# Feed-forward token split over two PSUM banks: 512 and 64 columns in place of 288 and 288

## The chip, the cores and the metric

The kernel runs on one core of a Trainium2 chip. Its time is the device time of one execution in microseconds; the figure quoted for a kernel is the median of several executions.

## The reference

The program computes one step of a decoder with two layers. It has 512 prompt tokens and 8 x 8 sample tokens, 576 in all, of 1024 channels. Each layer is a half-step feed-forward block, a mixer (three branches: short convolution, RWKV-7, differential attention, merged by gates) and a second half-step feed-forward block. The change touches the feed-forward blocks alone, four in all:

```python
def swiglu(h, w_gate, w_up, w_down):
    return (jax.nn.silu(h @ w_gate) * (h @ w_up)) @ w_down

x = x + 0.5 * swiglu(rms_norm(x, W['ffn1_norm'][l]), W['ffn1_w_gate'][l], W['ffn1_w_up'][l], W['ffn1_w_down'][l])
```

The hidden width D_FF is 2816, and all arrays are float32.

## The kernel before, in words

Activations lie with channels on the 128 partitions and the 576 tokens (NT) along the free axis: `x` is 128 x 8 x 576. Every dense product is done in a split form: a float32 number is held as a high part and a low part, both of type float32r, and three products stand for one (high x high, high x low, low x high). For the weights these parts are `whi` and `wlo` (ScalarE copies `raw` into `whi` at L279, VectorE subtracts into `wlo` at L283); for the activations `h_hi` and `h_lo`, and for the hidden layer `ffn_a_hi` and `ffn_a_lo`.

`products` (L286 to L302) issues one unit of work on TensorE (PE): one block of 128 output channels. For each chunk of 128 contraction rows (8 chunks for gate and up, 6 or 5 for the two parts of a down product) and for each of two halves of the tokens it issues three matmuls at L299, L300 and L301. Each matmul has its own load of 128 x 128 weights (PEld in the profile). A half is `NH` = 288 tokens, and its sums lie in a PSUM bank of its own: `dense0` and `dense1` (`self.D`) are two banks each, and each half fills the first 288 of the 512 columns of a bank.

A feed-forward stage (`ffn`, L456) begins with an RMS norm, which also writes h_lo chunk by chunk (L445). Then, twice (the hidden width is done in two halves of `HF` = 11 blocks), it runs 11 times a gate unit into `dense0` and an up unit into `dense1`, and then 8 down blocks, alternating between `dense0` and `dense1`. So a stage has 2 x (11 x 2 x 8 + 8 x 11) = 528 chunks and 3168 matmuls.

The banks are emptied as follows. After a gate unit, ScalarE takes Silu of both banks of `dense0` in one instruction (L518). After an up unit, VectorE multiplies both banks of `dense1` by it in one instruction (L545) into `ffn_prod`; ScalarE copies that to `ffn_a_hi` (L522), VectorE subtracts for `ffn_a_lo` (L548). After a down block, VectorE adds half of both banks to `x` in one instruction (L559). Semaphores order all this: `mm_done` counts finished units, `evac` counts emptied banks, `part_lo` counts written rows of `ffn_a_lo`, and PE waits for these and for `w_split`, the count of split weights. `chase` (L365) interleaves the splitting of the next unit's weights with these evacuations on ScalarE and VectorE.

The other stages with dense products (projections, merge) call `products` too, with the same halves.

Of the kernel before, what the change touches and what calls it, by code (L numbers as in the profile page):

```python
# [29 lines left out]
ALU = mybir.AluOpType  # L30
ACT = mybir.ActivationFunctionType
AX = mybir.AxisListType
ds = bass.ds
# [8 lines left out]
TP, NB, TS = 512, 8, 8  # L42
NS = NB * TS
NT = TP + NS
NH = NT // 2
# [125 lines left out]
class Core:  # L171
# [111 lines left out]
        dve.tensor_tensor(self.wlo[s][:], self.raw[s][:], self.whi[s][:].bitcast(F32), ALU.subtract)\  # L283
           .then_inc(self.w_split, 1)

    def products(self, pe, k, s, hi, lo, out, bank_use=None, first=True, last=True, ready=None):  # L286

        pe.wait_ge(self.w_split, 2 * k + s + 3)
        if bank_use is not None:
            pe.wait_ge(self.evac[bank_use[0]], bank_use[1])  # L290
        chunks = hi.shape[1]
        for c in range(chunks):
            if ready is not None:
                ready(c)
            w_hi, w_lo = self.whi[s][:, c, :], self.wlo[s][:, c, :]
            for half in range(2):
                t = slice(half * NH, (half + 1) * NH)
                o = out[:, half, 0:NH]
                pe.matmul(o, w_hi, hi[:, c, t], start=(first and c == 0), stop=False)  # L299
                pe.matmul(o, w_hi, lo[:, c, t], start=False, stop=False)  # L300
                mm = pe.matmul(o, w_lo, hi[:, c, t], start=False, stop=(last and c == chunks - 1))  # L301
        mm.then_inc(self.mm_done, 1)  # L302
# [153 lines left out]
    def ffn(self, l, which):  # L456
        nc, io, ev = self.nc, self.io, self.evac
        tile = self.region(which, self.r0)
        self.norm_tiles(tile)
        a_hi, a_lo = tile("a_hi", [P, HF, NT], F32R), tile("a_lo", [P, HF, NT], F32R)  # L460
        gate, prod = tile("gate", [P, NT]), tile("prod", [P, NT])
        wg = io[which + "_w_gate"].rearrange("l (c p) n -> p (l c) n", p=P)
        wu = io[which + "_w_up"].rearrange("l (c p) n -> p (l c) n", p=P)
        wd = io[which + "_w_down"].rearrange("l (c p) n -> p (l c) n", p=P)
        v0 = VEC[which + "_norm"][0]
        vec = self.vec[:, v0:v0 + KD]
        A, V, Q = (self.steps(s, which + n) for s, n in
                   ((self.act_steps, "A"), (self.dve_steps, "V"), (self.pe_steps, "Q")))
        KS = (HF + 1) // 2
        PAIRS = HF + KD  # L470
        pair = [h * PAIRS for h in range(2)]
        used = [h * (HF + KD // 2) for h in range(2)]

        with nc.Block() as block:
            @block.gpsimd
            def _(pool):
                self.credits(pool)

            @block.sync
            def _(sp):  # L480
                for h in range(2):
                    with sp.Fori(0, HF) as f:
                        for s, w in enumerate((wg, wu)):
                            self.load_w(sp, f + pair[h], s, w[:, ds(l * KD, KD), ds((f + h * HF) * P, P)])
                    with sp.Fori(0, KD) as c:
                        for s, (a, n) in enumerate(((0, KS), (KS, HF - KS))):
                            self.load_w(sp, c + (pair[h] + HF), s, wd[:, ds(l * KF + (h * HF + a), n), ds(c * P, P)])

            @block.tensor
            def _(pe):  # L490
                self.norm_pe(pe, V, Q)
                for h in range(2):
                    with pe.Fori(0, HF) as f:
                        for s in range(2):
                            self.products(pe, f + pair[h], s, self.h_hi, self.h_lo, self.D[s], (s, f + (used[h] + 1)),
                                          ready=(lambda c: V.wait(pe, f"hlo{c}")) if h == s == 0 else None)
                    with pe.Fori(0, KD // 2) as c:
                        for u in range(2):
                            k = c * 2 + (pair[h] + HF + u)
                            out, use = self.D[u], (u, c + (used[h] + HF + 1))  # L500
                            for s, r in enumerate((slice(0, KS), slice(KS, HF))):
                                def there(c, a=h * HF + r.start):
                                    pe.wait_ge(self.part_lo, a + c + 2)
                                self.products(pe, k, s, a_hi[:, r], a_lo[:, r], out, use if s == 0 else None,
                                              first=(s == 0), last=(s == 1), ready=there if u == 0 else None)

            @block.scalar
            def _(act):
                self.norm_act(act, A, V, Q, split=True)
                self.h_act(act, A, V)  # L510
                act.preload_act_table_set("silu_and_others")

                def silu_and_high(h):
                    def finish(f, j, _, s):
                        if s == 0:
                            act.wait_ge(self.mm_done, f * 2 + (2 * pair[h] + 3))
                            act.wait_ge(ev[1], f + (used[h] + 1))
                            act.activation(gate[:].rearrange("p (a t) -> p a t", a=2), self.D[0][:, :, 0:NH], ACT.Silu)\  # L518
                               .then_inc(ev[0], 1)
                            return  # L520
                        act.wait_ge(ev[1], f + (used[h] + 2))
                        act.activation(a_hi[:, ds(f, 1), :].rearrange("p a t -> p (a t)"), prod[:], ACT.Copy)\  # L522
                           .then_inc(self.part_hi, 1)
                    return finish
                none = lambda i, j, c, s: None
                self.chase(act, lambda k, s: self.split_hi(act, k, s),
                           [(HF, 1, silu_and_high(0)), (KD, 2, none), (HF, 1, silu_and_high(1)), (KD, 2, none)],
                           begun=True)

            @block.vector  # L530
            def _(dve):
                if which == "ffn1":
                    dve.tensor_copy(self.vec[:], self.vec_all[:, ds(l, 1), 0:NVEC].rearrange("p a n -> p (a n)"))
                    dve.tensor_copy(self.nlam[:], self.neg_lam[:, ds(l, 1)])
                    V.did(dve.tensor_copy(self.one_li[:], self.lam_init[:, ds(l + L, 1)]))
                self.h_dve(dve, A, V, vec)

                def times_up(h):
                    def finish(f, j, _, s):
                        if s == 0:  # L540
                            return
                        dve.wait_ge(self.mm_done, f * 2 + (2 * pair[h] + 4))
                        dve.wait_ge(ev[0], f + (used[h] + 2))
                        dve.wait_ge(self.part_lo, f + (h * HF + 1))
                        dve.tensor_tensor(prod[:].rearrange("p (a t) -> p a t", a=2), self.D[1][:, :, 0:NH],  # L545
                                          gate[:].rearrange("p (a t) -> p a t", a=2), ALU.mult).then_inc(ev[1], 1)
                        dve.wait_ge(self.part_hi, f + (h * HF + 1))
                        dve.tensor_tensor(a_lo[:, ds(f, 1), :].rearrange("p a t -> p (a t)"), prod[:],  # L548
                                          a_hi[:, ds(f, 1), :].rearrange("p a t -> p (a t)").bitcast(F32),
                                          ALU.subtract).then_inc(self.part_lo, 1)  # L550
                    return finish

                def add_down(h):
                    def finish(c, u, _, s):
                        if s == 0:
                            return
                        dve.wait_ge(self.mm_done, c * 2 + (2 * (pair[h] + HF) + 4))
                        xs = self.x[:, ds(c, 1), :].rearrange("p a (b t) -> p (a b) t", b=2)
                        dve.scalar_tensor_tensor(xs, self.D[u][:, :, 0:NH], 0.5, xs, ALU.mult, ALU.add)\  # L559
                           .then_inc(ev[u], 1)  # L560
                    return finish
                self.chase(dve, lambda k, s: self.split_lo(dve, k, s),
                           [(HF, 1, times_up(0)), (KD, 2, add_down(0)), (HF, 1, times_up(1)), (KD, 2, add_down(1))],
                           begun=True)
# [1565 lines left out]
```

## Time and profile before

| | before |
|---|---|
| runs | 4200.07, 4207.09, 4210.77 us; median 4207.09 us |
| profiled execution | 4204.36 us, span 4202.6 us |
| mean granted TensorE clock | 0.932 |
| PE, PEld busy | 3703.1 us (88%), 3472.7 us (83%) |
| DVE, ACT, POOL busy | 1590.4 us (38%), 1175.0 us (28%), 367.3 us (9%) |
| feed-forward stages | four stretches with 425.5 us of busy PE each |

PE is TensorE's matmuls, PEld its weight loads, which overlap the matmuls; DVE is VectorE, ACT ScalarE, POOL GpSimd. Matmuls are pipelined: a matmul's row is longer than the distance to the next one's start, and this distance is what a stream of them costs. A granted clock of 1.00 is 2.4 GHz, 0.50 is 1.2 GHz. A plain float32 matmul stands in the trace as two instructions.

### The profile page before, as it was taken

How to read it: one execution, taken by the hardware profiler on the slowest of the kernel's cores; microseconds unless marked ns; L12 is line 12 of the kernel's file. 1: busy time of each engine (PE TensorE's matmuls, PEld its weight loads, DVE VectorE, ACT ScalarE, POOL GpSimd, SP SyncE). 2: the span in 40 equal slices, each digit the busy share in tenths (PEclk: the TensorE clock that was granted, in tenths of full speed). 3: DMA queues.
4: the chain of work that ended last, by engine and by line, in shares of the span. 5: the costliest groups of instructions: out<-in, count | busy, mean ns of one | idle time of the engine just before them, and what ended most of it. 6: DMA issues, size and time to landing. Idle time of an engine off the chain costs nothing. (4 is left out here: it accounts for less than half of the span.)

```text
span 4202.6 us, 81529 instructions
## 1 busy us (share of the span) xinstructions
PE 3703.1 (88%) x32956; PEld 3472.7 (83%) x32956; DVE 1590.4 (38%) x2280; ACT 1175.0 (28%) x1829; POOL 367.3 (9%) x598
## 2 busy tenths in 40 slices
PE   6999898788889867999989998986898897789997
PEld 5999897657777767999989998975586786689997
DVE  4333424323434445332343334252244443443333
ACT  2222222232323322222232222132323333222222
POOL 0000003300223200000000000051003330000000
PEclk9999999878998989999999999997799998899998
DMA  2232322372111132222222323234521112322222
GB/s 75 78 88 77 90 80 90 113 242 80 48 40 33 52 107 77 80 80 85 65 76 76 89 76 91 65 111 157 189 71 50 38 36 91 90 65 79 86 77 66
DMA packets 524943, 352.88 MB, mean 84 GB/s; under 512 B 33314, under 2 KB 474573, under 8 KB 523955
## 3 DMA queue, kind: packets, MB, share of 16 engines
q1 hardware_dynamic: 503214, 342.64, 27.0%
q10 hardware_dynamic: 21508, 7.28, 0.7%
q8 instruction: 142, 2.33, 0.2%
q14 instruction: 79, 0.64, 0.1%
HBM read 321.34 MB, written 28.51 MB: 83 GB/s over the span
## 5 line engine op out<-in xcount | busy, mean ns | idle before, releaser
L299 PE MATMUL dense<-h_hi,whi 128*128 128x288 f32 x4032 | 1204.5, 299 | 65.3 <-DVE h_lo L445 58.5
L300 PE MATMUL dense<-h_lo,whi 128*128 128x288 f32 x4032 | 1195.9, 297 | 0.0
L301 PE MATMUL dense<-h_hi,wlo 128*128 128x288 f32 x4032 | 1191.6, 296 | 0.0
L283 DVE TENSOR_TENSOR wlo<-raw,whi 128x1024 fp32r<-128x1024 f32 x444 | 543.5, 1225 | 1541.8 <-ACT whi L279 1541.8
L279 ACT ACTIVATE whi<-raw 128x1024 fp32r<-128x1024 f32 x444 | 468.8, 1060 | 1546.4 <-PE dense L301 1533.8
L299 PEld LDWEIGHTS dense<-h_hi,whi 128*128 128x128 f32 x4032 | 761.6, 189 | 73.4 <-issue 60.2
L301 PEld LDWEIGHTS dense<-h_hi,wlo 128*128 128x128 f32 x4032 | 765.7, 190 | 0.0
L300 PEld LDWEIGHTS dense<-h_lo,whi 128*128 128x128 f32 x4032 | 763.7, 189 | 0.0
L299 PE MATMUL dense<-ffn_a_hi,whi 128*128 128x288 f32 x1408 | 416.8, 296 | 0.0
L300 PE MATMUL dense<-ffn_a_lo,whi 128*128 128x288 f32 x1408 | 415.4, 295 | 0.0
L301 PE MATMUL dense<-ffn_a_hi,wlo 128*128 128x288 f32 x1408 | 413.9, 294 | 0.0
L301 PEld LDWEIGHTS dense<-ffn_a_hi,wlo 128*128 128x128 f32 x1408 | 265.2, 188 | 0.0
L300 PEld LDWEIGHTS dense<-ffn_a_lo,whi 128*128 128x128 f32 x1408 | 264.4, 188 | 0.0
L299 PEld LDWEIGHTS dense<-ffn_a_hi,whi 128*128 128x128 f32 x1408 | 263.8, 187 | 0.0
L331 PE MATMUL dense<-h_hi,whi 128*128 128x288 f32 x768 | 261.5, 341 | 0.0
L299 PE MATMUL dense<-y_hi,whi 128*128 128x288 f32 x384 | 130.7, 340 | 115.9 <-DVE merge_acc L1978 86.0
L332 PE MATMUL dense<-h_lo,whi 128*128 128x288 f32 x768 | 229.5, 299 | 0.0
L333 PE MATMUL dense<-h_hi,wlo 128*128 128x288 f32 x768 | 229.1, 298 | 0.0
L269 POOL MEMSET junk<- 128x1 f32 x104 | 4.3, 98 | 2549.8 <-POOLq L262 2549.8
L299 PEld LDWEIGHTS dense<-y_hi,whi 128*128 128x128 f32 x384 | 86.0, 224 | 122.5 <-DVE wlo L283 118.2
L331 PEld LDWEIGHTS dense<-h_hi,whi 128*128 128x128 f32 x768 | 146.9, 191 | 22.8 <-issue 7.9
L1103 PE MATMUL extra<-ident,page 128*128 128x128 f32 x512 | 98.7, 350 | 67.5 <-DMA page<-in_cache_k_dram 49.1
(342 smaller groups left out, 4978.9 us busy)
## 6 DMA issues: line engine op xcount, KB each, us to landing
raw<-in_w_in_dram SPq DMA_DIRECT2D x124, 512.0 KB, 3.9
raw<-in_ffn_w_gate_dram SPq DMA_DIRECT2D x88, 512.0 KB, 3.8
raw<-in_ffn_w_up_dram SPq DMA_DIRECT2D x88, 512.0 KB, 3.8
page<-in_cache_k_dram SPq DMA_DIRECT2D x128, 256.0 KB, 3.5
page<-in_cache_v_dram SPq DMA_DIRECT2D x128, 256.0 KB, 4.6
raw<-in_ffn_w_down_dram SPq DMA_DIRECT2D x64, 384.0 KB, 3.3
raw<-in_ffn_w_down_dram SPq DMA_DIRECT2D x64, 320.0 KB, 3.2
merge_gate<-gates_scratch SPq DMA_DIRECT2D x16, 864.0 KB, 5.1
```

What stands on the lines that cost most here:

```text
L269: pool.memset(self.junk[:, i:i + 1], 0.0).then_inc(s, n)
L279: act.activation(self.whi[s][:], self.raw[s][:], ACT.Copy).then_inc(self.w_hi, 1)
L283: dve.tensor_tensor(self.wlo[s][:], self.raw[s][:], self.whi[s][:].bitcast(F32), ALU.subtract)\
L299: pe.matmul(o, w_hi, hi[:, c, t], start=(first and c == 0), stop=False)
L300: pe.matmul(o, w_hi, lo[:, c, t], start=False, stop=False)
L301: mm = pe.matmul(o, w_lo, hi[:, c, t], start=False, stop=(last and c == chunks - 1))
L331: pe.matmul(o, w_hi, self.h_hi[:, c, t], start=(c == 0), stop=False)
L332: pe.matmul(o, w_hi, self.h_lo[:, c, t], start=False, stop=False)
L333: mm = pe.matmul(o, w_lo, self.h_hi[:, c, t], start=False, stop=(c == KD - 1))
L1103: tr = pe.transpose(self.E[n % 2][:, 0, j * P:(j + 1) * P], kp[s][hf * 4 + j][:, c * P:(c + 1) * P], self.ident[:])
```

## The change

`products` takes a list of token ranges. Its default is the two halves as before; the feed-forward stage hands it 0 to 512 and 512 to 576. The first bank of a pair then holds 512 columns, the second 64. Since the two ranges are no longer of one length, each evacuation in the stage becomes two instructions, one for each bank, and the semaphore is raised by the second. The other stages keep 288 and 288.

```diff
     def products(self, pe, k, s, hi, lo, out, bank_use=None, first=True, last=True, ready=None,
+                 tokens=(slice(0, NH), slice(NH, NT))):
...
-            for half in range(2):
-                t = slice(half * NH, (half + 1) * NH)
-                o = out[:, half, 0:NH]
+            for half, t in enumerate(tokens):
+                o = out[:, half, 0:t.stop - t.start]
                 pe.matmul(o, w_hi, hi[:, c, t], start=(first and c == 0), stop=False)
                 pe.matmul(o, w_hi, lo[:, c, t], start=False, stop=False)
                 mm = pe.matmul(o, w_lo, hi[:, c, t], start=False, stop=(last and c == chunks - 1))
...
+        tokens = (slice(0, TP), slice(TP, NT))
+        parts = lambda bank: [(bank[:, i, 0:t.stop - t.start], t) for i, t in enumerate(tokens)]
...
-                            act.activation(gate[:].rearrange("p (a t) -> p a t", a=2), self.D[0][:, :, 0:NH], ACT.Silu)\
-                               .then_inc(ev[0], 1)
+                            for o, t in parts(self.D[0]):
+                                silu = act.activation(gate[:, t], o, ACT.Silu)
+                            silu.then_inc(ev[0], 1)
...
-                        dve.tensor_tensor(prod[:].rearrange("p (a t) -> p a t", a=2), self.D[1][:, :, 0:NH],
-                                          gate[:].rearrange("p (a t) -> p a t", a=2), ALU.mult).then_inc(ev[1], 1)
+                        for o, t in parts(self.D[1]):
+                            mul = dve.tensor_tensor(prod[:, t], o, gate[:, t], ALU.mult)
+                        mul.then_inc(ev[1], 1)
...
-                        xs = self.x[:, ds(c, 1), :].rearrange("p a (b t) -> p (a b) t", b=2)
-                        dve.scalar_tensor_tensor(xs, self.D[u][:, :, 0:NH], 0.5, xs, ALU.mult, ALU.add)\
-                           .then_inc(ev[u], 1)
+                        for o, t in parts(self.D[u]):
+                            xs = self.x[:, ds(c, 1), t].rearrange("p a t -> p (a t)")
+                            add = dve.scalar_tensor_tensor(xs, o, 0.5, xs, ALU.mult, ALU.add)
+                        add.then_inc(ev[u], 1)
```

Both calls of `products` in `ffn` also get `tokens=tokens`.

## Rows read from the trace of the kernel before

**Rows 1.** The page: busy time, share of the span and instructions by engine.

```profile
PE 3703.1 (88%) x32956; PEld 3472.7 (83%) x32956; DVE 1590.4 (38%) x2280; ACT 1175.0 (28%) x1829; POOL 367.3 (9%) x598
```

**Rows 2.** Feed-forward stages: us; PE, PEld, DVE, ACT, POOL busy (instructions); clock, DMA.

```profile
53.00:481.00 428.00, 425.51 (x3168) 424.30 (x3168) 142.68 (x148) 111.13 (x126) 0.00 (x0) 1.00 0.26 76
...
3736.00:4164.00 428.00, 425.41 (x3168) 424.21 (x3168) 142.69 (x148) 111.30 (x126) 0.00 (x0) 1.00 0.26 76
sum 1712.00, PE 1702.10 PEld 1697.58 DVE 570.70 ACT 445.12 POOL 0.00; mean PE 425.52 PEld 424.39 DVE 142.68 ACT 111.28 POOL 0.00
```

**Rows 3.** Groups in the first stage: busy us, mean ns, idle before and releaser.

```profile
L279 ACT ACTIVATE whi<-raw 128x1024 fp32r<-128x1024 f32 x74 | 78.6, 1062 | 258.2 <-PE dense L301 258.2
...
L545 DVE TENSOR_TENSOR ffn_prod<-dense,ffn_gate 128x576 f32<-128x576 f32 x22 | 16.5, 751 | 0.0
...
L518 ACT ACTIVATE ffn_gate<-dense 128x576 f32<-128x576 f32 x22 | 13.9, 632 | 0.0
```

**Rows 4.** Timeline (start us, length us) of PE in the first stage.

```profile
80.09 0.30 PE L299 MATMUL dense<-h_hi,whi 128*128 128x288 f32 x1
...
80.23 0.29 PE L300 MATMUL dense<-h_lo,whi 128*128 128x288 f32 x1
80.23 0.19 PEld L301 LDWEIGHTS dense<-h_hi,wlo 128*128 128x128 f32 x1
...
80.49 0.29 PE L299 MATMUL dense<-h_hi,whi 128*128 128x288 f32 x1
```

**Rows 5.** Windows: 100 us within the first stage.

```profile
80.00:180.00 100.00, 100.00 (x752) 100.00 (x752) 29.80 (x31) 25.69 (x31) 0.00 (x0) 1.00 0.29 84
```

**Rows 6.** Timeline of PE at the first stage's start.

```profile
54.19 0.44 PE L299 MATMUL dense<-h_hi,whi 128*128 128x288 f32 x1
...
54.91 0.46 PE L299 MATMUL dense<-h_hi,whi 128*128 128x288 f32 x1
```

**Rows 7.** Windows: the same start.

```profile
54.00:56.50 2.50, 2.50 (x12) 2.44 (x12) 2.43 (x5) 1.37 (x2) 0.00 (x0) 0.50 0.00 0
```

**Rows 8.** Line L1132 from 870 to 872: durations ns min/median/max, forms.

```profile
L1132 PEld LDWEIGHTS extra<-sample_e,sample_S x17: 132/192/192, 869.8 to 871.7; 128*128 128x128 f32 x15, 128*64 128x64 f32 x2
```

**Rows 9.** Weight loads of 32 and of 64 columns, whole span, by line.

```profile
L1113 PEld LDWEIGHTS dense<-sample_kt,sample_qs x256: 106/110/178, 837.6 to 3024.9; 128*32 128x32 f32 x128
...
L1494 PEld LDWEIGHTS dense<-rwkv_TM,rwkv_over_GM x288: 129/135/228, 1140.9 to 3499.7; 64*64 64x64 f32 x144
```

**Rows 10.** Timeline of L1132 from 870.6 to 871.4, merged rows.

```profile
870.42 1.17 PE L1132 MATMUL extra<-sample_e,sample_S 128*128 128x32 f32 x9
870.50 1.08 PEld L1132 LDWEIGHTS extra<-sample_e,sample_S 128*128 128x128 f32 x9
```

**Rows 11.** Windows with L1132 alone: PE, PEld, then the clock.

```profile
870.40:871.60 1.20, 1.20 (x12) 1.19 (x11) 1.00 1.04 347
```

**Rows 12.** Plain float32 at 512 columns: timeline, and its group.

```profile
2859.22 1.88 PE L828 MATMUL extra<-proj,attn_qm 128*128 128x512 f32 x4
...
L828 PE MATMUL extra<-proj,attn_qm 128*128 128x512 f32 x4 | 1.9, 593 | 0.0
```

**Rows 13.** Timeline of PE where it waits for h_lo.

```profile
60.84 0.40 PE L299 MATMUL dense<-h_hi,whi 128*128 128x288 f32 x1 [0.46 <-DVE h_lo L445]
...
62.36 0.40 PE L299 MATMUL dense<-h_hi,whi 128*128 128x288 f32 x1 [0.47 <-DVE h_lo L445]
```

**Rows 14.** Groups that read 512 or 64 columns of PSUM, whole span.

```profile
L1177 ACT ACTIVATE sample_kt<-extra 128x512 f32<-128x512 f32 x96 | 57.3, 597 | 83.1 <-PE extra L1103 82.2
L1661 ACT ACTIVATE rwkv_yt<-extra 128x64 f32<-128x64 f32 x64 | 14.3, 223 | 122.3 <-PE extra L1494 122.3
...
L1240 DVE COPY sample_kt<-extra 128x512 f32<-128x512 f32 x32 | 22.1, 692 | 123.8 <-PE extra L1103 123.8
L1778 DVE SCALAR_TENSOR_TENSOR rwkv_S<-extra,rwkv_pin,rwkv_SP 128x64 f32<-128x64 f32 x64 | 18.2, 284 | 52.6 <-PE extra L1494 52.6
```

**Rows 15.** Timeline: the last add of the first stage.

```profile
480.29 0.76 DVE L559 SCALAR_TENSOR_TENSOR x<-dense,x 128x576 f32<-128x576 f32 x1 [5.75 <-PE dense L301]
```

More of the change, by code:

```diff
@@ L284, in split_lo, with products @@
            .then_inc(self.w_split, 1)
-    def products(self, pe, k, s, hi, lo, out, bank_use=None, first=True, last=True, ready=None):
+    def products(self, pe, k, s, hi, lo, out, bank_use=None, first=True, last=True, ready=None,
+                 tokens=(slice(0, NH), slice(NH, NT))):
         pe.wait_ge(self.w_split, 2 * k + s + 3)
@@ L495, in _ @@
                             self.products(pe, f + pair[h], s, self.h_hi, self.h_lo, self.D[s], (s, f + (used[h] + 1)),
-                                          ready=(lambda c: V.wait(pe, f"hlo{c}")) if h == s == 0 else None)
+                                          ready=(lambda c: V.wait(pe, f"hlo{c}")) if h == s == 0 else None, tokens=tokens)
                     with pe.Fori(0, KD // 2) as c:
@@ L504, in _ @@
                                 self.products(pe, k, s, a_hi[:, r], a_lo[:, r], out, use if s == 0 else None,
-                                              first=(s == 0), last=(s == 1), ready=there if u == 0 else None)
+                                              first=(s == 0), last=(s == 1), ready=there if u == 0 else None, tokens=tokens)
             @block.scalar
```

## Prediction

> **What bounds the kernel now.** I read the page first. TensorE is busy for 88% of the span, VectorE for 38% [rows 1]. The change touches only the four feed-forward stages, so next I asked for the busy time in those four stretches. Each holds 3168 matmuls, PE is busy for 425.5 of 428 us on the mean, and the four together are 1.7 ms of the 4.2 ms span [rows 2]. In the same stretch ScalarE and VectorE are busy for 111 and 143 us, and the ScalarE group at L279 sat idle for 258.2 us before its 74 instructions, waiting for PE [rows 2, 3]. So in these stages nothing but the stream of matmuls and their weight loads sets the time. The timeline shows its grain: from one matmul's start to the next it is 0.13 to 0.14 us, and each weight load starts with the matmul ahead of the one that it serves (L301's at 80.23 beside L300's matmul at 80.23) [rows 4]. For the mean I took 100 us from the middle of a stage: 752 matmuls touch that stretch, so (100 + 0.295) / 751 or 752 = 133.4 to 133.6 ns from start to start, where 0.295 us is the row's own length [rows 4, 5]; I use 133.5.
>
> A half is 288 columns, and at 2.4 GHz 288 columns are 120 ns. In the first microseconds of a stage the granted clock is 0.50, and three matmuls take 0.72 us (54.19 to 54.91), 240 ns each, which is 288 columns at 1.2 GHz with nothing over [rows 6, 7]. So the stream takes one clock per column, and at full clock 13.5 ns come on top.
>
> **What the change does to the matmuls.** The number of matmuls, of weight loads and of columns stays: for a chunk of 128 contraction rows there were six matmuls of 288 columns, and there will be three of 512 and then three of 64. With F for the fixed part, six by (120 + F) before and 3 x (213.3 + F) + 3 x (26.7 + F) after are the same. What breaks the tie is the weight load. All six matmuls of a chunk load 128 columns of weights. A load shows 187 to 192 ns for 128 columns, 129 to 135 for 64, 106 to 110 for 32 [rows 4, 8, 9]. The slope is about 0.83 ns a column, so 107 ns of a 128-column load are its columns, and about 80 are latency. As long as the matmul ahead streams for 120 or 213 ns, 107 ns are covered. Behind a matmul of 64 columns (27 ns) they aren't.
>
> The trace has such a place. At L1132 each recorded matmul streams 32 plain-float columns (two clocks a column, so 27 ns, just what 64 columns will take) against weights of 128 x 128: nine loads in 1.08 us, (1.08 - 0.192) / 8 = 111 ns from one to the next, with nine matmuls beside them, at a granted clock of 1.00 [rows 8, 10, 11]. There the load alone sets the pace. It starts as the matmul before takes its own weights, and only one is ahead. I take 111 ns for each of the three narrow matmuls, whether the exposed load is that of the second and third narrow one or that of the next chunk's first wide one: three per chunk follow a narrow matmul.
>
> These weights are float32r, L1132's are float32. Their load rows (187 and 192 ns) are nearly the same, so I carry the price over; a little more, 122, is the upper end, if the 11 ns that the float32r stream has over the float32 one (below) fall on the load.
>
> For the wide matmul no row has float32r at 512 columns. From below: plain-float passes of 512 columns take (1.88 - 0.593) / 3 = 429 ns at two clocks a column, 2.3 ns above 426.7, so 213.3 + 2.5 = 216 [rows 12]. From above: if the 13.5 ns of a 288-column matmul grow with the columns, 213.3 x 133.5 / 120 = 237. Between them, if these 13.5 ns are a fixed price for each matmul, 227. I take 227: the excess is not there at half clock, so it isn't a cost per column of the array, and a load runs beside each matmul once, whatever its width.
>
> Sum for a chunk: 3 x 227 + 3 x 111 = 1014 ns, against 6 x 133.5 = 801: +213 ns. A stage has 3168 / 6 = 528 chunks, four stages 2112: +450 us.
>
> The Trainium skill bears on this in "TensorE: Matmul & The Clock Gate", section "Back-to-back issue gap": it prices an isolated matmul at its columns over 2.4 GHz plus 2.5 ns, with a floor of about 25 ns for the smallest. By that alone a pair of 512 and 64 would cost 215.8 + 29.2 = 245 ns and a pair of 288 the same 245, and the change would give nothing; the page itself says that this under-counts where a load goes with each small matmul. The rows of L1132 side with that warning: 111 ns where the formula would give some 29.
>
> **Small terms.** *Start of a stage.* The first eight chunks wait for h_lo: PE sat idle until 60.84 and 62.36, 1.52 us apart [rows 13]. A chunk of 1.01 us still fits, so seven of these eight chunks don't pay: 4 x 7 x 0.213 = -6 us. Three or so of them run at half clock, where a chunk would take 3 x 427 + 3 x 213 = 1.92 us in place of 1.44; that delay of 3 x 0.48 = 1.4 us is caught up in the same waits, of which each leaves 1.52 - 1.01 = 0.5.
>
> *Evacuations split in two.* Silu takes 632 ns for 576 columns now [rows 3]; ScalarE reads of PSUM take 597 for 512 columns and 223 for 64, so 820: +0.19 us, 88 times. VectorE's product takes 751; 692 + 284 = 976: +0.23 us, 88 products and 64 adds [rows 3, 14]. I cost these at nothing: each releases a bank that PE wants again a whole unit later (8 chunks, 6.4 us now, 8.1 then), and the engines are idle for two thirds of the stretch [rows 2]. Without that cover it would be 152 x 0.2 = 30 us. Behind the longer product on VectorE stand L548 and the next split of weights at L283; PE wants that split one unit later, and ScalarE's part of it, L279, now idles 258.2 / 74 = 3.5 us before each instruction until PE lets it begin [rows 3], so a delay of 0.2 us is absorbed before PE sees it. At the turn from up to down, PE takes the last row of ffn_a_lo only as its eleventh chunk, 10 x 0.8 = 8 us after the first. The only exposed one is the last add of a stage, which waits for the stage's last matmul [rows 15]: 4 x 0.2 = +1 us.
>
> *Not touched.* No transfer is added, removed or moved; each waits for a split that waits for PE, so with a slower PE all arrive earlier. The waits are the same: the increment goes onto the second instruction of each pair.
>
> **Sum.** 450 - 6 + 1 = 445 us on the profiled execution of 4204.4 us (span 4202.6): 4649, say **4650 us**, 10.6% slower. The median of the runs is 4207.1, 0.06% above that execution, which is nothing here. About 0.3%, 12.6 us, is what a measurement can tell from no change.
>
> Its own range: 216 and 111 give 981 ns a chunk, +380 - 5 = 4579; 237 and 122 give 1077, +583 - 5 = 4782.
>
> **Rivals.**
> *Loads run ahead (no change, or faster).* If PE could hold weights for more than the next matmul, the narrow loads would be fetched during the wide streams: six loads are 6 x 111 = 666 ns, less than the 801 of a chunk. With the fixed 13.5 ns the chunk stays at 801 and the time at 4204; if those 13.5 ns were a clash of load and stream that goes away, 3 x 216 + 3 x 29 = 735, -66 ns, -139 us: 4065. It decides as soon as the three narrow loads cost less than 3 x 40 ns together. Against it: each load starts within 0.01 us of the matmul before the one it serves, though a load's 107 ns leave the loader 26 ns of each 133 to start earlier [rows 4]. The Trainium skill's same page, in the table at its head, gives TensorE a queue of 64 with a window that pulls weight loads ahead of matmuls in flight; the rows show one load ahead, and no more. 4% for no change, 4% for faster.
>
> *Partial cover.* At L1132 the matmul row starts 0.03 us behind that of a load, which would be early for weights that take 107: a load starts at 870.50, so the one before it at 870.39, and a matmul at 870.42 [rows 10]. If a narrow matmul really runs that early, the three cost 27 + 2 x 111 + 3 = 252 in place of 333: 933 ns a chunk, +132, 4204 + 279 - 5 = 4478. 6%.
>
> *The narrow matmul is dearer.* If float32r at 64 columns were done in two passes with a load each, as plain float is (the code writes two matmuls of 512 there, the trace has four [rows 12]), the three would cost 666, the chunk 1347, +546: 4204 + 1153 - 5 = 5352. No row has float32r at any width but 288, so it can't be excluded. Beside it stands the clock: were it to halve in the narrow stretches, more would be lost still; at L1132 it stayed at 1.00 [rows 11]. 6% together.
>
> *An evacuation becomes the bound* adds at most the 30 us above, and only if chunks got shorter; it lies within the range.
>
> **How the numbers follow.** 80% for exposed loads (4579 to 4782), 6% partial cover, 6% dearer, 4% unchanged, 4% faster. The range reaches from the partial cover to the top of the likeliest: 4480 to 4780. Slower 92%, same 4%, faster 4%.
>
> **What would show it.** In each feed-forward stretch 3168 matmuls with PE busy for about 425 + 111 = 536 us (445 / 4) in place of 425. Two forms of each of L299 to L301's matmuls, 128x512 and 128x64. In the timeline: three starts 0.22 to 0.24 us apart, then three 0.11 us apart, loads following one another without a gap behind the narrow ones. Two ScalarE rows of about 597 and 223 ns for Silu. The rest of the span unchanged. The prediction is wrong if narrow matmuls start 0.04 us apart (loads run ahead), if the trace holds more than 3168 matmuls in a stage or loads of more than 200 ns at full clock (dearer), or if PE shows waits for L545, L518 or L559.

## The result, and the profile after

The changed kernel takes 4663.34 us (median of four, 4656.55 to 4669.34); the kernel before, on the same chip, 4204.32 us. The ratio is 1.109, 95% interval 1.1067 to 1.1112: 459 us slower. The forecast was 4650 us.

The page of the profiled execution (span 4663.5 us, part 1) shows TensorE busy for 463 us more, with the same number of matmuls and loads as in [rows 1], and the other engines nearly as before:

```profile
PE 4166.4 (89%) x32956; PEld 3677.1 (79%) x32956; DVE 1600.8 (34%) x2432; ACT 1179.6 (25%) x1917; POOL 369.4 (8%) x598
```

The windows on the four feed-forward stages (us; busy time and instructions of PE, PEld, DVE, ACT, POOL; granted clock) answer to [rows 2]:

```profile
52.00:600.00 548.00, 546.66 (x3168) 478.04 (x3168) 145.17 (x186) 112.26 (x148) 0.00 (x0) 0.99 0.20 59
1789.00:2333.50 544.50, 543.18 (x3168) 477.98 (x3168) 145.29 (x185) 112.70 (x148) 0.00 (x0) 0.99 0.21 60
2355.00:2901.50 546.50, 544.95 (x3168) 479.45 (x3168) 145.53 (x186) 112.78 (x149) 0.00 (x0) 0.99 0.21 60
4082.00:4625.00 543.00, 540.97 (x3168) 475.91 (x3168) 145.35 (x186) 112.63 (x148) 0.00 (x0) 1.00 0.21 60
```

3168 matmuls a stage still, but 544 us of PE in place of 425.5. From the first matmul's start to the last one's the four stages sum to 2175.4 us against 1706.5, +468.9; all the rest of the span is 7.9 us shorter (2488.1 against 2496.0), and 468.9 - 7.9 is the whole difference of the spans. The stage is where the time went, and nothing came back elsewhere.

The grain of it stands in the timeline of the weight loads alone (start, length), one chunk and a little more; it answers to [rows 4]:

```profile
80.14 0.19 PEld L300 LDWEIGHTS dense<-h_lo,whi 128*128 128x128 f32 x1
80.25 0.19 PEld L301 LDWEIGHTS dense<-h_hi,wlo 128*128 128x128 f32 x1
80.36 0.19 PEld L299 LDWEIGHTS dense<-h_hi,whi 128*128 128x128 f32 x1
80.47 0.19 PEld L300 LDWEIGHTS dense<-h_lo,whi 128*128 128x128 f32 x1
80.70 0.19 PEld L301 LDWEIGHTS dense<-h_hi,wlo 128*128 128x128 f32 x1
80.93 0.19 PEld L299 LDWEIGHTS dense<-h_hi,whi 128*128 128x128 f32 x1
81.17 0.19 PEld L300 LDWEIGHTS dense<-h_lo,whi 128*128 128x128 f32 x1
```

Each load serves the matmul after the one that it starts with. Those at 80.14, 80.25 and 80.36 start with the three narrow matmuls, and each is followed by the next 0.11 us later: the loader runs without a gap, though a narrow matmul has 27 ns of columns. Those at 80.47, 80.70 and 80.93 start with the three wide ones, 0.23 us apart. Chunk: 81.17 - 80.14 = 1.03 us.

The matmul rows of the same microseconds look different, and this is a trap:

```profile
80.14 0.19 PE L299 MATMUL dense<-h_hi,whi 128*128 128x64 f32 x1
80.17 0.28 PE L300 MATMUL dense<-h_lo,whi 128*128 128x64 f32 x1
80.28 0.28 PE L301 MATMUL dense<-h_hi,wlo 128*128 128x64 f32 x1
80.39 0.47 PE L299 MATMUL dense<-h_hi,whi 128*128 128x512 f32 x1
80.70 0.39 PE L300 MATMUL dense<-h_lo,whi 128*128 128x512 f32 x1
```

The second narrow matmul's row begins 0.03 us after the first one's, and the first wide one's at 80.39, 0.08 us before its weights are in. I read it so: such a row begins when the matmul before has streamed, and is longer by the wait, 0.28 in place of 0.19 and 0.47 in place of 0.39. The sum over the chunk is that of the loads, 1.03 us.

The evacuations are two rows each (groups of the first stage; busy us, mean ns, idle before), against one of 751 and one of 632 in [rows 3]. ScalarE's split L279 waits for PE longer than before, 372.9 us:

```profile
L279 ACT ACTIVATE whi<-raw 128x1024 fp32r<-128x1024 f32 x74 | 78.4, 1059 | 372.9 <-PE dense L301 372.9
...
L549 DVE TENSOR_TENSOR ffn_prod<-dense,ffn_gate 128x512 f32<-128x512 f32 x22 | 15.0, 683 | 0.0
L521 ACT ACTIVATE ffn_gate<-dense 128x512 f32<-128x512 f32 x22 | 12.8, 580 | 0.0
...
L521 ACT ACTIVATE ffn_gate<-dense 128x64 f32<-128x64 f32 x22 | 4.8, 217 | 0.0
L549 DVE TENSOR_TENSOR ffn_prod<-dense,ffn_gate 128x64 f32<-128x64 f32 x22 | 4.7, 213 | 0.0
```

### The profile page after: what moved, and what is told of

Its sections match the earlier page's. It is cut to its first block and busy times, and to the rows that moved or that the text cites. A ratio compares the mean times of both kernels' runs of the same rounds, so it can differ in the third digit from the quotient of the medians.

```text
span 4663.5 us, 81825 instructions
## 1 busy us (share of the span) xinstructions
PE 4166.4 (89%) x32956; PEld 3677.1 (79%) x32956; DVE 1600.8 (34%) x2432; ACT 1179.6 (25%) x1917; POOL 369.4 (8%) x598
## 5 line engine op out<-in xcount | busy, mean ns | idle before, releaser
L299 PE MATMUL dense<-h_hi,whi 128*128 128x512 f32 (+1 forms) x4032 | 1313.5, 326 | 60.3 <-DVE h_lo L445 53.8
L300 PE MATMUL dense<-h_lo,whi 128*128 128x512 f32 (+1 forms) x4032 | 1303.6, 323 | 0.0
L301 PE MATMUL dense<-h_hi,wlo 128*128 128x512 f32 (+1 forms) x4032 | 1277.7, 325 | 0.0
L279 ACT ACTIVATE whi<-raw 128x1024 fp32r<-128x1024 f32 x444 | 468.0, 1058 | 1996.8 <-PE dense L301 1983.9
L299 PE MATMUL dense<-ffn_a_hi,whi 128*128 128x512 f32 (+1 forms) x1408 | 470.5, 334 | 0.0
L300 PE MATMUL dense<-ffn_a_lo,whi 128*128 128x512 f32 (+1 forms) x1408 | 467.0, 332 | 0.0
L301 PE MATMUL dense<-ffn_a_hi,wlo 128*128 128x512 f32 (+1 forms) x1408 | 454.8, 335 | 0.0
L331 PE MATMUL dense<-h_hi,whi 128*128 128x288 f32 x768 | 261.1, 340 | 0.0
L332 PE MATMUL dense<-h_lo,whi 128*128 128x288 f32 x768 | 229.2, 298 | 0.0
L333 PE MATMUL dense<-h_hi,wlo 128*128 128x288 f32 x768 | 228.5, 298 | 0.0
```

The source lines that it names most:

```text
L279: act.activation(self.whi[s][:], self.raw[s][:], ACT.Copy).then_inc(self.w_hi, 1)
L331: pe.matmul(o, w_hi, self.h_hi[:, c, t], start=(c == 0), stop=False)
L332: pe.matmul(o, w_hi, self.h_lo[:, c, t], start=False, stop=False)
L333: mm = pe.matmul(o, w_lo, self.h_hi[:, c, t], start=False, stop=(c == KD - 1))
```

## The experiments

Theory A: a narrow matmul costs the 128-column weight load that starts with it, some 111 ns, since one load ahead is all that TensorE holds. Theory B: float32r streams slowly when it is narrow, four clocks a column; for 64 columns that comes to the same 107 ns, so the changed kernel can't tell A from B. Theory C: something with a fixed price, such as the evacuations in two parts or an uneven division of the tokens.

### Other widths

Only the division in `ffn` is changed, here 448 and 128:

```diff
-        tokens = (slice(0, TP), slice(TP, NT))
+        tokens = (slice(0, 448), slice(448, NT))
```

> Tokens divided 448 and 128. Theory A, the exposed weight load: a narrow matmul costs the 111 ns of the load that follows behind it, whatever its width up to about 235 columns. Wide matmul 187 + 15 = 202 ns, chunk 3 x (202 + 111) = 939 ns against 801 before, so 4204 + 0.138 x 2112 - 5 = 4490 us. Theory B, a narrow float32r matmul streams at four clocks a column: 128 columns take 213 + 4 ns, chunk 1257, so 5160 us. Theory C, a fixed extra of some 70 ns for a narrow matmul as with 64 columns: no change from 4663 us.

Measured: 4488.71 us, ratio to before 1.0674 (1.0656 to 1.0692).

> Tokens divided 384 and 192. Theory A: 192 columns stream in 80 + 14 = 94 ns, still under the load's 111; wide 160 + 15 = 175; chunk 858, so 4204 + 0.057 x 2112 - 5 = 4319 us. Theory B: narrow 320 + 4, chunk 1497, 5670 us. Theory C: 4663 us.

Measured: 4311.29 us, ratio 1.0265 (1.0247 to 1.0282). Its timeline of loads:

```profile
79.84 0.19 PEld L300 LDWEIGHTS dense<-h_lo,whi 128*128 128x128 f32 x1
79.95 0.19 PEld L301 LDWEIGHTS dense<-h_hi,wlo 128*128 128x128 f32 x1
80.06 0.19 PEld L299 LDWEIGHTS dense<-h_hi,whi 128*128 128x128 f32 x1
80.17 0.19 PEld L300 LDWEIGHTS dense<-h_lo,whi 128*128 128x128 f32 x1
80.35 0.19 PEld L301 LDWEIGHTS dense<-h_hi,wlo 128*128 128x128 f32 x1
```

The three loads that start with the matmuls of 192 columns are again 0.11 us apart; the next pair, with a matmul of 384 between, 0.18. Three times as many columns as 64, and the price of a narrow matmul is the same.

> Tokens divided 320 and 256, evacuations in two instructions. Theory A: 256 columns stream in 107 + 13 = 120 ns, over the load's 111, so nothing is exposed: chunk 3 x (147 + 120) = 801, 4204 us, within 0.3% of before. Theory B: 256 columns are not narrow, the same. Theory C: 4663 us.

Measured: 4195.31 us, ratio 0.9982 (0.9972 to 0.9992), under the 0.3% that counts here. In the feed-forward stage it is the same as before: 425.24 us of PE for 3168 matmuls, against 425.51 in [rows 2].

```profile
52.00:480.00 428.00, 425.24 (x3168) 424.24 (x3168) 145.06 (x186) 112.61 (x148) 0.00 (x0) 1.00 0.26 76
```

All three are within 9 us of theory A: +286, +109 and -7 us against the 4202.77 us of before on the same chip. B is out by 671 and 1359 us at 448 and 384, C by 174 to 468.

### A smaller load

```diff
             for half, t in enumerate(tokens):
-                o = out[:, half, 0:t.stop - t.start]
-                pe.matmul(o, w_hi, hi[:, c, t], start=(first and c == 0), stop=False)
+                n = P // 2 if t.stop - t.start == NS else P
+                o = out[0:n, half, 0:t.stop - t.start]
+                pe.matmul(o, w_hi[:, 0:n], hi[:, c, t], start=(first and c == 0), stop=False)
```

and so for the other two matmuls.

> 512 and 64 as in the change, but the narrow matmuls load only 64 of the 128 weight columns (the upper 64 output channels of the sample tokens are left out). Theory A: a load of 64 columns costs 53 + 5 = 58 ns; of the three loads behind narrow matmuls two are of this size and one, for the next wide matmul, stays at 111. Chunk 690 + 58 + 58 + 111 = 917 in place of 1023, so 4663 - 0.106 x 2112 = 4440 us. Theory B: the stream of 64 columns sets the 111 ns, so no change, 4663 us.

Measured: 4435.37 us, ratio 1.0557 (1.054 to 1.0575), 228 us less than the changed kernel. The loads:

```profile
80.54 0.13 PEld L300 LDWEIGHTS dense<-h_hi,whi 128*64 128x64 f32 x1
80.76 0.14 PEld L301 LDWEIGHTS dense<-h_lo,whi 128*64 128x64 f32 x1
80.82 0.14 PEld L302 LDWEIGHTS dense<-h_hi,wlo 128*64 128x64 f32 x1
80.88 0.19 PEld L300 LDWEIGHTS dense<-h_hi,whi 128*128 128x128 f32 x1
80.99 0.19 PEld L301 LDWEIGHTS dense<-h_lo,whi 128*128 128x128 f32 x1
```

The streams are the same 64 columns, but the two loads of 64 weight columns that start with narrow matmuls take 0.06 us each; the third load behind a narrow matmul, 128 columns for the next wide one, still takes 0.11. So the price is that of the load, in proportion to its columns, and not that of the narrow stream: theory B falls here by itself. The edit also halves the output channels of the narrow matmuls; the last experiment of this section does that where the load is covered, and there it takes 1.7 ns off a matmul, against some 50 here.

The Trainium skill prices a load in "TensorE: Matmul & The Clock Gate", section "LDWEIGHTS (loading the stationary operand)", at its columns over 1.2 GHz; from that I estimate 107 and 53 ns for 128 and 64 columns. The 0.11 and 0.06 us of these rows, at a granted clock of 1.00, agree with it. At 0.50 they don't: in the first stage of the changed kernel the loads behind narrow matmuls start at 53.78, 53.99, 54.21 and 54.42, 0.21 us apart.

### The order of wide and narrow

```diff
-            for half, t in enumerate(tokens):
-                o = out[:, half, 0:t.stop - t.start]
-                pe.matmul(o, w_hi, hi[:, c, t], start=(first and c == 0), stop=False)
-                pe.matmul(o, w_hi, lo[:, c, t], start=False, stop=False)
-                mm = pe.matmul(o, w_lo, hi[:, c, t], start=False, stop=(last and c == chunks - 1))
+            banks = [(out[:, i, 0:t.stop - t.start], t) for i, t in enumerate(tokens)]
+            end = last and c == chunks - 1
+            for o, t in banks:
+                pe.matmul(o, w_hi, hi[:, c, t], start=(first and c == 0), stop=False)
+            for o, t in banks:
+                pe.matmul(o, w_hi, lo[:, c, t], start=False, stop=False)
+            for o, t in banks:
+                mm = pe.matmul(o, w_lo, hi[:, c, t], start=False, stop=end)
```

> 512 and 64 as in the change, but in the order wide, narrow, wide, narrow, wide, narrow, so that no two narrow matmuls follow one another. If weights for only one matmul ahead can be held (theory A), a load still starts with each narrow matmul and 111 ns are exposed behind each: chunk 1022, no change from 4663 us, within 10 us. If a load could begin while the wide matmul still streams (loads run ahead by two), the narrow one would be covered on both sides: 3 x (230 + 40) = 810 ns a chunk, about 4220 us.

Measured: 4666.68 us, ratio 1.1105 (1.1085 to 1.1125): as the changed kernel. In its timeline of loads each row holds two:

```profile
80.21 0.30 PEld L300 LDWEIGHTS dense<-h_hi,whi 128*128 128x128 f32 x2
80.55 0.30 PEld L302 LDWEIGHTS dense<-h_lo,whi 128*128 128x128 f32 x2
80.90 0.30 PEld L304 LDWEIGHTS dense<-h_hi,wlo 128*128 128x128 f32 x2
81.24 0.19 PEld L300 LDWEIGHTS dense<-h_hi,whi 128*128 128x128 f32 x1
```

The second load of a row starts 0.30 - 0.19 = 0.11 us after the first, and the next row follows 0.23 to 0.24 us later: one load for the narrow matmul, one for the wide, three times a chunk. A wide matmul on both sides doesn't cover the load that starts with a narrow one. Nothing here was loaded more than one matmul ahead.

### The wide matmuls alone

```diff
             for half, t in enumerate(tokens):
+                if t.stop - t.start == NS and (c or not first):
+                    continue
                 o = out[:, half, 0:t.stop - t.start]
-                pe.matmul(o, w_hi, hi[:, c, t], start=(first and c == 0), stop=False)
+                m1 = pe.matmul(o, w_hi, hi[:, c, t], start=(first and c == 0), stop=(t.stop - t.start == NS))
+                if t.stop - t.start == NS:
+                    continue
```

> 512 and 64, but of the narrow matmuls only the first of each unit's first chunk is issued, so the sample tokens' sums are left out; evacuations stay. Theory A and the size of the wide term: chunk 3 x 230 = 690 ns, plus 240 x 0.111 = 27 us for the narrow ones that stay: 4663 - (1022 - 690) x 2.112 + 27 = 3989 us. If the wide matmul were 227 as forecast 3970, if 216 (its lower bound) 3900.

Measured: 3991.01 us, ratio 0.95 (0.9486 to 0.9515). By the time alone that fits a wide matmul of 230 ns; the forecast's 227 would have given 3970, outside the runs (3989.42 to 3993.84). The rows of this run say something else. They are loads from one narrow matmul to the next, one unit of 8 chunks (the second load of a row of two starts with the narrow matmul):

```profile
85.86 0.41 PEld L301 LDWEIGHTS dense<-h_hi,whi 128*128 128x128 f32 x2
...
88.04 0.19 PEld L301 LDWEIGHTS dense<-h_hi,whi 128*128 128x128 f32 x1
88.27 0.19 PEld L304 LDWEIGHTS dense<-h_lo,whi 128*128 128x128 f32 x1
88.49 0.19 PEld L305 LDWEIGHTS dense<-h_hi,wlo 128*128 128x128 f32 x1
88.72 0.19 PEld L301 LDWEIGHTS dense<-h_hi,whi 128*128 128x128 f32 x1
...
91.44 0.41 PEld L301 LDWEIGHTS dense<-h_hi,whi 128*128 128x128 f32 x2
```

Where one wide matmul follows another, three take 88.72 - 88.04 = 0.68 us: 227 ns each, as forecast. The whole unit takes 91.44 - 85.86 = 5.58 us, 0.14 more than 8 x 0.68. So one narrow matmul costs 140 ns, 0.11 us for its load and some 30 ns more, which lie on the six or so wide ones behind it (234, 230, 236, 228, 232 and 232 ns from load to load, then 227 again). The sum with 227 comes to 3970 + 240 x 0.03 = 3977; the rest of the span was 10 us longer in this profile (2498.3 us) than in that of the changed kernel, which makes 3987; the profiled run took 3989.42.

### The evacuations alone

```diff
-        tokens = (slice(0, TP), slice(TP, NT))
+        tokens = (slice(0, NH), slice(NH, NT))
```

> Tokens 288 and 288 as before, only the evacuations (Silu, the product, the add) are issued as two instructions, one for each bank. Prediction: covered, +1 us, within 0.3% of before. Rival, the evacuation is on the path: 152 x 0.2 = 30 us, 4234 us.

Measured: 4197.26 us, ratio 0.9988 (0.9978 to 0.9998). Its first stage holds PE for 425.19 us, as before, though VectorE and ScalarE have 186 and 148 instructions in place of 148 and 126:

```profile
52.00:480.00 428.00, 425.19 (x3168) 423.97 (x3168) 145.03 (x186) 112.70 (x148) 0.00 (x0) 1.00 0.26 76
```

The second instruction of each pair is covered. Theory C has nothing left.

### What the 13.5 ns over the columns are

The kernel before, with a parameter `narrow` that the feed-forward stage sets:

```diff
             for half in range(2):
                 t = slice(half * NH, (half + 1) * NH)
-                o = out[:, half, 0:NH]
-                pe.matmul(o, w_hi, hi[:, c, t], start=(first and c == 0), stop=False)
+                n = P // 2 if narrow and not (first and c == 0) and not (last and c == chunks - 1) else P
+                o = out[0:n, half, 0:NH]
+                pe.matmul(o, w_hi[:, 0:n], hi[:, c, t], start=(first and c == 0), stop=False)
```

> The kernel before, but in the feed-forward stages the matmuls of 1632 of the 2112 chunks load 64 of the 128 weight columns (half of the output channels lack these chunks). If the 11 ns that a float32r matmul of 288 columns has at full clock over its columns and 2.5 ns come from the load that runs beside it, they halve: 1632 x 6 x -5.5 ns = -54 us, 4150 us. If they belong to the matmul or to its columns, no change, 4204 us.

Measured: 4184.26 us, ratio 0.9956 (0.9938 to 0.9973). The stage shows 421.30 us of PE where 425.51 stood in [rows 2]:

```profile
52.00:476.00 424.00, 421.30 (x3168) 419.38 (x3168) 142.73 (x148) 111.18 (x126) 0.00 (x0) 0.99 0.27 77
```

4.2 us a stage over 408 x 6 matmuls is 1.7 ns for each, where the clash of load and stream would give 5.5. Halving the load takes a small part of the excess; most of it stays with the matmul. Its cause stays open.

## Why the prediction was right, step by step

**What bounds the stage** was right: PE has no idle time in the changed stages beyond their starts, and the waits of ScalarE's split for PE grew from 258.2 us [rows 3] to 372.9.

**The narrow matmul, 111 ns**, carried over from L1132's float32 rows [rows 10], was right to the row: three loads 0.11 us apart. That the load and not the stream makes it, which the prediction took from the slope of the load rows, is shown by the smaller load and by the width of 192.

**The wide matmul, 227 ns**, was right among wide ones, as the run with the wide matmuls alone shows, but as the term of the chunk it was 2 to 4 ns too small: 229 to 231. From 100 to 400 us in the first stage and from 1850 to 2150 in the second, 300.4 us over the number of matmuls is 1.027 and 1.020 us a chunk, so (1.027 - 0.333) / 3 = 231 and (1.020 - 0.333) / 3 = 229:

```profile
100.00:400.00 300.00, 300.00 (x1755) 262.51 (x1755) 75.82 (x97) 59.51 (x78) 0.00 (x0) 1.00 0.22 65
1850.00:2150.00 300.00, 300.00 (x1767) 264.13 (x1766) 76.66 (x97) 61.20 (x81) 0.00 (x0) 1.00 0.22 64
```

So the excess of some 13 ns is a price for each matmul, the same at 288 columns (133.35 - 120) and at 512 among wide ones (226.7 - 213.3), and not one that grows with the columns. What the forecast lacked is what wide matmuls cost more close behind narrow ones, 7 to 14 ns a chunk (1.020 or 1.027 less 0.680 and 0.333). Why they cost more is open.

The 133.5 ns of before was a little high. Over 300 us of its first stage, 300.3 us over 2252 matmuls is 133.35 ns, a chunk of 0.800 us:

```profile
100.00:400.00 300.00, 300.00 (x2252) 300.00 (x2252) 94.69 (x96) 76.66 (x88) 0.00 (x0) 1.00 0.28 82
```

Together the two were worth 18 us: chunks of 1.027 x 528 + 1.020 x 1584 against 0.800 x 2112 are +468 us, not +450. Why the first stage has 7 ns more a chunk than the other three is open; such a step of a whole stage stands elsewhere too (with the smaller load, three stages of 485.8 us from first to last matmul and one of 489.3).

**The start of a stage, -6 us**, did not come: it is about +1 (each stage's length less its 528 chunks: 17.6 us in all after, 17.0 before). The prediction had cold chunks, those at a granted clock of 0.50, of 1.92 us, which is what they take, but only about three of them, to be caught up in the waits for h_lo. There were five, five, seven and two, and in the first three stages no wait for h_lo is left. A cold chunk of 1.92 us is longer than the 1.52 from one h_lo to the next [rows 13], so each one puts the stage off. Before, a cold chunk took 1.44 us, and the four stages came to 426.6 us each, whether the clock came back after 3.2 us or after 6.1. More of this below.

**Evacuations and the last add, +1 us**: covered, as said.

So +468 + 1 - 8 (the rest of the span, whose stages weren't changed, took between 2475.8 and 2498.3 us in the profiles of this study) = +461, against the forecast's +445. The -8 is spread that nobody forecast. It is luck that it brought the sum nearer; the stages by themselves came to +469.

**The rivals.** *Loads run ahead* is refuted by the alternating order. *Partial cover* rested on the matmul rows that begin 0.03 us behind a load; the rows still begin so, and the price is the full 333 for three, so such a start is no sign that the weights are used. The prediction's own sign for loads that run ahead, narrow matmuls that start 0.04 us apart, would have misled in the same way: the first two rows of a chunk start 0.03 us apart (80.14 and 80.17). *The narrow matmul is dearer*: no second pass (3168 matmuls a stage), and the clock stays at 1.00 after the start.

## What to carry to other kernels

A matmul that streams for less time than its successor's weights need to load costs the load. Here that is 111 ns for 128 columns of 4-byte weights, so 256 columns cost nothing extra, 192 cost 17 ns and 64 some 70 ns each, against what their columns and the fixed excess of some 13 ns make; at 512 and 64 the wide ones behind them add 7 to 14 ns a chunk. When a free axis has to be divided, first look for a division in which every piece covers a load; 320 and 256 is as good as 288 and 288, and 512 and a remainder is not. Before such a change, look for any row in the trace with the same weights and few columns, and read the distance between loads there, not between matmuls.

## What was not expected of the hardware

At the start of a stage, where PE had been idle for 7.24 us, the granted clock stays at 0.50 for longer in three of the four stages of the changed kernel. The windows on its first stage, and then those of the kernel before:

```profile
54.00:61.80 7.80, 7.80 (x27) 6.64 (x26) 7.58 (x11) 3.80 (x6) 0.00 (x0) 0.50 0.01 2
```

```profile
57.50:61.80 4.30, 3.35 (x21) 2.51 (x19) 4.19 (x7) 1.79 (x4) 0.00 (x0) 1.00 0.01 4
```

By the granted clock it took 9.5, 9.5, 13.3 and 3.5 us from a stage's first matmul to full clock with 512 and 64, and 3.9, 6.1, 3.2 and 3.7 us before; with the alternating order 6.2, 6.9, 4.9 and 3.9, and with 320 and 256 between 3.3 and 3.8. Up to these points PE's rows show no gap in either kernel; the gaps of the second window, waits for h_lo, come after the clock is back at 1.00. It is one profile of each kernel and a few us in all; the cause wasn't tried.
